# q and k projected once, their halves exchanged by SBUF transfers, and a reordered first retention chunk

### Which function is being tuned?

```python
h = rmsnorm(x, norm_mix_pre[l])
proj = h @ w_in[l].astype(dt)
(q, k, v, g_ret, sc_b, sc_c, sc_x, cf_a, cf_b, gate_logits) = jnp.split(proj, split_idx, axis=-1)
qh = rotary(q.reshape(B, S, 4, 64), pos)
kh = rotary(k.reshape(B, S, 4, 64), pos) * (64 ** -0.5)
o = head_groupnorm(retention_chunkwise(qh, kh, vh))      # chunks of 128 tokens
y_ret = (jax.nn.silu(g_ret) * o) @ w_ret_out[l]
...
def rotary(x, pos):                                      # half = 32
    x1, x2 = x[..., :half], x[..., half:]
    return jnp.concatenate([x1 * cos - x2 * sin, x2 * cos + x1 * sin], axis=-1)
```

### What does the change do?

The projection of q and of k is made once, with 256 columns each. ScalarE copies the result to SBUF in f32 (PR), four transfers by SyncE write it with the 32-row halves exchanged (PX), and VectorE multiplies PR by the cosine, PX by the sine and adds, each pass over 128x1024. The first 512 tokens of k and q come ahead of the retention, with transposes of late tiles and the first cf projection between them; the second 512 tokens come inside chunk 0. The table of convolution taps (cf_taps) moves from ahead of the retention to behind chunk 2 on VectorE. In each chunk the statistics come ahead of the state update. The first loads are reordered: four tiles of x before the rotation table and the other four, the identity apart from the other constants, weight loads from GpSimd between the roots of the tiles instead of ahead of them.

```diff
 def weight_blocks():
-    blocks = [("q", 8, 512), ("k", 8, 512), ("v", 8, 512), ("g", 8, 512)]
-    blocks += [("cf%d" % j, 8, 256) for j in range(4)]
+    blocks = [("k", 8, 256), ("q", 8, 256), ("cf0", 8, 256), ("v", 8, 512), ("g", 8, 512)]
+    blocks += [("cf%d" % j, 8, 256) for j in range(1, 4)]
...
 # TensorE
-            for s in range(NS):
-                qk(s)
+            for s in range(NS):
+                qk(s, "k", 0)
+                transposes(s, "m", 6 if s > 0 else 4)
+                qk(s, "q", 0)
+                if s == 0:
+                    transposes(s, "m", 5)
+                cf_front(s, 0, 0)
+                for t in range(7 if s > 0 else 6, 8):
+                    transposes(s, "m", t)
                 ret(s)
...
+            def qk(s, which, pt):
+                ...
+                for c in range(2):
+                    for kc in range(8):
+                        t = pe.e.matmul(PS[:, b + c, :], lhsT=W[:, kc, c * 128:(c + 1) * 128],
+                                        rhs=HT[:, kc, pt * 512:(pt + 1) * 512], start=kc == 0, stop=kc == 7)
...
-                cf_front(s, 0, 0)
                 for i in range(8):
-                    ret_front(s, i)
-                    if i < 7:
+                    ret_vg(s, i)
+                    if i == 0:
+                        cf_front(s, 0, 1)
+                        qk(s, "k", 1)
+                    ret_scores(s, i)
+                    if i == 0:
+                        qk(s, "q", 1)
+                    elif i < 7:
                         cf_front(s, (i + 1) // 2, (i + 1) % 2)
...
 # ScalarE
+            def qk(s, which, pt):
+                ...
+                act.e.activation(out=PR[0 if which == "k" else 1], in_=PS[:, b:b + 2, :], func=AF.Copy).then_inc(qk_act.h, qk_act.inc(key))
...
 # VectorE
+            def cosine(s, which, pt):
+                ...
+                dve.wait_ge(px_in[w], (s, pt))
+                dve.e.tensor_tensor(out=PR[w], in0=PR[w], in1=ROPE[pt][:, 0, :].unsqueeze(1).to_broadcast([128, 2, 512]), op=ALU.mult
+                                    ).then_inc(qk_dve.h, qk_dve.inc(key + (0,)))
+            def sine(s, which, pt):
+                ...
+                dve.e.tensor_tensor(out=PX[w], in0=PX[w], in1=ROPE[pt][:, 1, :].unsqueeze(1).to_broadcast([128, 2, 512]), op=ALU.mult
+                                    ).then_inc(qk_dve.h, qk_dve.inc(key + (1,)))
+                dve.e.tensor_tensor(out=dst[:, :, cols], in0=PR[w], in1=PX[w], op=ALU.add
+                                    ).then_inc(qk_dve.h, qk_dve.inc((s, "rope", which, pt)))
+                if which == "q":
+                    dve.e.tensor_tensor(out=QXT[:, :, cols].rearrange("p c (r n) -> p c r n", n=128),
+                                        in0=QT[:, :, cols].rearrange("p c (r n) -> p c r n", n=128),
+                                        in1=xi.unsqueeze(2).to_broadcast([128, 2, 4, 128]), op=ALU.mult
+                                        ).then_inc(qk_dve.h, qk_dve.inc((s, "qx", pt)))
...
-                qk(s)
-                cf_taps(s)
+                cosine(s, "k", 0)
+                sine(s, "k", 0)
                 cf_front(s, 0, 0)
+                cosine(s, "q", 0)
+                sine(s, "q", 0)
                 for i in range(8):
+                    if i == 0:
+                        cf_front(s, 0, 1)
                     ret_front(s, i)
                     if i >= 1:
                         ret_norm(s, i - 1)
-                    if i < 7:
+                    if 1 <= i < 7:
                         cf_front(s, (i + 1) // 2, (i + 1) % 2)
                     ret_state(s, i)
+                    if i == 0:
+                        cosine(s, "k", 1)
+                        sine(s, "k", 1)
+                        cosine(s, "q", 1)
+                        sine(s, "q", 1)
...
+                    elif i == 2:
+                        cf_taps(s)
...
 # GpSimd, at the start
-            for b in range(4):
-                if b > 0:
-                    pool.wait_ge(x_in[3 if b == 1 else 7], 0)
-                load(b)
-                loaded[0] += 1
-            load_after(-1)
             for t in range(8):
+                if t == 0 or t >= 2:
+                    load_after(-1, 1)
                 root_x((0, "m", t))
+            load_after(-1)
...
 # SyncE
-            sp.e.dma_start(out=CST[:], in_=cst_d).then_inc(cst_in.h, cst_in.inc("cst", 16))
-            for t in range(1, 8):
+            sp.e.dma_start(out=ident_f, in_=cst_d[:, C_ID:C_ID + 128]).then_inc(id_in.h, id_in.inc("id", 16))
+            for t in range(1, 4):
                 x_load(0, t)
             rope(0, 0)
+            for t in range(4, 8):
+                x_load(0, t)
+            sp.e.dma_start(out=CST[:, C_DM:], in_=cst_d[:, C_DM:]).then_inc(cst_in.h, cst_in.inc("cst", 16))
             rope(0, 1)
...
+            def exchange(s, which, pt):
+                w = 0 if which == "k" else 1
+                sp.wait_ge(qk_act, (s, which, pt))
+                for r in range(4):
+                    sp.e.dma_start(out=PX[w][(r ^ 1) * 32:(r ^ 1) * 32 + 32], in_=PR[w][r * 32:(r + 1) * 32]
+                                   ).then_inc(px_in[w].h, px_in[w].inc((s, pt), 16))
```

More of the change, by code:

```diff
@@ L49, in prep_layer_stream @@
     w_in = np.asarray(inp["w_in"][l], dtype=np.float32)
-    perm = np.array([h * 64 + (i + 32) % 64 for h in range(4) for i in range(64)])
-    q = w_in[:, 0:256]
-    k = w_in[:, 256:512]
     parts = {}
-    parts["q"] = np.concatenate([q, q[:, perm]], axis=1)
-    parts["k"] = np.concatenate([k, k[:, perm]], axis=1)
+    parts["q"] = w_in[:, 0:256]
+    parts["k"] = w_in[:, 256:512]
     parts["v"] = w_in[:, 512:1024]
@@ L262, in build @@
     ROPE = [place(66, [2, 512], F32), place(36, [2, 512], F32)]
-    T1, T2 = [place(40 + 2 * i, [512], F32) for i in range(2)], [place(44 + 2 * i, [512], F32) for i in range(2)]
+    PR, PX = [place(40 + 4 * i, [2, 512], F32) for i in range(2)], [place(8 + 4 * i, [2, 512], F32) for i in range(2)]
     CX, SB = [place(48 + 2 * i, [512], F32) for i in range(2)], [place(48 + 2 * i, [512], F32) for i in range(2)]
@@ L318, in build @@
     with nc.cleanup_on_exit():
-        cst_in, pv_in, wd_in = Sem(nc, "cst_in"), Sem(nc, "pv_in"), Sem(nc, "wd_in")
+        id_in, cst_in, pv_in, wd_in = Sem(nc, "id_in"), Sem(nc, "cst_in"), Sem(nc, "pv_in"), Sem(nc, "wd_in")
         gpost_in, gpre_in = Sem(nc, "gpost_in"), Sem(nc, "gpre_in")
@@ L326, in build @@
         sh_in = [Sem(nc, "sh_in%d" % i) for i in range(4)]
+        px_in = [Sem(nc, "px_in%d" % i) for i in range(2)]
         pre_mm, qk_mm, ret_mm, sc_mm = Sem(nc, "pre_mm"), Sem(nc, "qk_mm"), Sem(nc, "ret_mm"), Sem(nc, "sc_mm")
         cf_mm, ln_mm, mrg_mm, y_mm, up_mm = Sem(nc, "cf_mm"), Sem(nc, "ln_mm"), Sem(nc, "mrg_mm"), Sem(nc, "y_mm"), Sem(nc, "up_mm")
-        pre_act, ret_act, sc_act, cf_act = Sem(nc, "pre_act"), Sem(nc, "ret_act"), Sem(nc, "sc_act"), Sem(nc, "cf_act")
+        pre_act, qk_act, ret_act, sc_act, cf_act = Sem(nc, "pre_act"), Sem(nc, "qk_act"), Sem(nc, "ret_act"), Sem(nc, "sc_act"), Sem(nc, "cf_act")
         ln_pool, ln_act, mrg_act, post_act, up_act = Sem(nc, "ln_pool"), Sem(nc, "ln_act"), Sem(nc, "mrg_act"), Sem(nc, "post_act"), Sem(nc, "up_act")
@@ L339, in build @@
         pre_pool, post_pool, ret_pool, up_pool = Sem(nc, "pre_pool"), Sem(nc, "post_pool"), Sem(nc, "ret_pool"), Sem(nc, "up_pool")
-        sems = [cst_in, pv_in, wd_in, gpost_in, gpre_in, *x_in, *rope_in, *ring_in, *out_sent, *sh_in,
+        sems = [id_in, cst_in, pv_in, wd_in, gpost_in, gpre_in, *x_in, *rope_in, *ring_in, *out_sent, *sh_in, *px_in,
                 pre_mm, qk_mm, ret_mm, sc_mm, cf_mm, ln_mm, mrg_mm, y_mm, up_mm,
-                pre_act, ret_act, sc_act, cf_act, ln_act, mrg_act, post_act, up_act,
+                pre_act, qk_act, ret_act, sc_act, cf_act, ln_act, mrg_act, post_act, up_act,
                 cst_dve, pre_dve, qk_dve, ret_dve, sc_dve, cf_dve, ln_dve, mrg_dve, post_dve, up_dve,
@@ L383, in transposes, with ret_vg @@
                 tr.then_inc(pre_mm.h, pre_mm.inc(k))
[L385 to L411, removed]
+            def qk(s, which, pt):
+                W = ring(s, which)
+                block_ready(s, which)
+                ht_ready(s, "m", pt * 4 + 3)
+                key = (s, which, pt)
+                b, free = banks.take(("qk",) + key, qk_act, key, 2)
+                for f in free:
+                    pe.wait_ge(*f)
+                for c in range(2):
+                    for kc in range(8):
+                        t = pe.e.matmul(PS[:, b + c, :], lhsT=W[:, kc, c * 128:(c + 1) * 128],
+                                        rhs=HT[:, kc, pt * 512:(pt + 1) * 512], start=kc == 0, stop=kc == 7)
+                t.then_inc(qk_mm.h, qk_mm.inc(key))
+                if pt == 1:
+                    qk_mm.note(("block", block_no[(s, which)]))
+            def ret_vg(s, i):
                 tok = slice(i * 128, (i + 1) * 128)
```

(134 more changed lines are left out.)

### What did one profiled run look like?

One profiled execution on the slowest core, in us unless ns is written; L12 is line 12 of the kernel. 1 busy time (PEld: TensorE's weight loads), 2 busy tenths in 40 slices (PEclk: granted clock), 3 DMA queues, 4 the chain that ended last, 5 costly groups with the idle time before them and its releaser, 6 DMA issues.

```text
span 2313.5 us, 33078 instructions; the slowest of 8 cores (2301.3 to 2313.5 us)
## 1 busy us (share of the span) xinstructions
PE 2201.7 (95%) x11608; PEld 1017.5 (44%) x11608; DVE 1296.0 (56%) x1980; ACT 843.2 (36%) x1289; POOL 551.6 (24%) x649
## 2 busy tenths in 40 slices
PE   1999999999999999999989999999999999999998
PEld 0444444444444444444434444444444444444443
DVE  1653447774564545777355354577736634467752
ACT  2153225443235323544213532354422452244431
POOL 1111004443211101444210110244421111044420
PEclk9999999999999999999999999999999999999999
DMA  7334444862135343674233534277513253337611
GB/s 188 74 68 88 80 78 88 142 115 48 37 75 103 72 76 71 119 132 91 97 114 75 108 62 82 55 136 127 94 19 73 67 106 70 73 64 145 106 33 55
DMA packets 53506, 202.75 MB, mean 88 GB/s; under 512 B 8544, under 2 KB 8544, under 8 KB 46176
## 3 DMA queue, kind: packets, MB, share of 16 engines
q0 software_dynamic: 31680, 153.11, 36.7%
q1 hardware_dynamic: 21664, 47.53, 6.8%
HBM read 328.07 MB, written 8.39 MB: 145 GB/s over the span
## 4 chain that ended last, share of the span: by engine, by line
PE 83%; DVE 7%; issue 3%; ACT 3%; DMA 2%; POOL 1%; SPq 0%; DVEq 0%; ACTq 0%; POOLq 0%
PE PS L646 24%; PE PS L597 14%; PE PS L695 13%; PE PS L517 7%; PE PS L609 7%; PE PS L401 4%; PE PS L625 4%; PE PS L551 3%; DMA X<-x 1%; ACT arena L770 1%; PE PS L420 1%; PE PS L426 1%; DVE RS L977 1%; PE PS L566 1%; PE PS L381 1%
## 5 line engine op out<-in xcount | busy, mean ns | idle before, releaser
L646 PE MATMUL PS<-HT,RING 128*128 128x512 bf16 x2816 | 614.4, 380 | 12.4 <-ACT HT L741 5.1
L646 PEld LDWEIGHTS PS<-HT,RING 128*128 128x128 bf16 x2816 | 275.3, 98 | 344.9 <-issue 19.4
L597 PE MATMUL PS<-HT,RING 128*128 128x512 bf16 x1536 | 362.9, 379 | 0.0
L695 PE MATMUL PS<-arena 128*128 128x512 bf16 x1408 | 307.0, 379 | 0.0
L847 ACT ACTIVATE arena<-PS,PVt 128x1024 f32<-128x1024 f32 x176 | 195.8, 1114 | 301.8 <-PE PS L646 301.8
L1124 DVE SCALAR_TENSOR_TENSOR arena<-PS,PVt,arena 128x1023 f32<-128x1023 f32 x176 | 225.7, 1283 | 122.4 <-ACT FH L849 70.9
L1275 POOL TENSOR_TENSOR arena<-arena 128x1024 bf16<-128x1024 f32 x88 | 207.3, 2356 | 355.9 <-DVE arena L1132 180.6
L1088 DVE SCALAR_TENSOR_TENSOR arena<-arena,PS 128x512 f32<-128x512 f32 x192 | 131.9, 687 | 254.9 <-PE PS L609 237.8
L1200 POOL DMA_DIRECT2D RING<-wst x176 | 99.6, 570 | 672.5 <-PE PS L609 462.8
L837 ACT ACTIVATE arena<-PS 128x512 f32<-128x512 f32 x192 | 113.7, 597 | 357.1 <-PE PS L597 347.3
L1127 DVE SCALAR_TENSOR_TENSOR arena<-PS,PVt,arena 128x1022 f32<-128x1022 f32 x176 | 225.5, 1281 | 19.4 <-DVE arena L1124 1.4
(11 more groups left out here) (100 smaller groups left out, 2131.0 us busy)
## 6 DMA issues: line engine op xcount, KB each, us to landing
RING<-wst POOLq DMA_DIRECT2D x104, 512.0 KB, 6.7
RING<-wst POOLq DMA_DIRECT2D x32, 1152.0 KB, 9.3
RING<-wst POOLq DMA_DIRECT2D x24, 1024.0 KB, 8.6
arena<-wst POOLq DMA_DIRECT2D x44, 512.0 KB, 8.2
arena<-arena SPq DMA_DIRECT2D x256, 65.8 KB, 2.0
RING<-wst POOLq DMA_DIRECT2D x16, 768.0 KB, 14.4
X<-x SPq DMA_DIRECT2D x16, 512.0 KB, 5.1
out<-X SPq DMA_DIRECT2D x16, 512.0 KB, 2.6
```

The lines of the kernel that those rows point to most:

```text
L597: t = pe.e.matmul(PS[:, b, :], lhsT=Wg[:, kc, br * 128:(br + 1) * 128], rhs=HT[:, kc, sl], start=kc == 0, stop=kc == 7)
L646: u = pe.e.matmul(PS[:, at[gv] + pt, :], lhsT=W[:, kc, gv * 128:(gv + 1) * 128], rhs=HT[:, kc, pt * 512:(pt + 1) * 512], start=kc == 0, st ...
L695: y = pe.e.matmul(PS[:, b + h, :], lhsT=ACTT[:, kc, t * 128:(t + 1) * 128], rhs=WD[:, kc, h * 512:(h + 1) * 512], start=kc == 0, stop=kc = ...
```

### How fast was the old version?

| | before |
|---|---|
| time, median of 3 | 2314.87 us |
| the profiled execution's own time | 2315.01 us |
| its span, slowest core (4) | 2313.5 us |
| spans of the eight cores | 2301.3 to 2313.5 us |
| granted TensorE clock, share of full | 0.994 to 0.997 |
| busy: PE / DVE / ACT / POOL | 2201.7 / 1296.0 / 843.2 / 551.6 us |
| share of the chain that ended last: PE / DVE / ACT / DMA | 83% / 7% / 3% / 2% |

### Faster or slower?

The kernel needs nearly the same time, 0.23% more.

The changed kernel took 2322.38 us (median of 8 runs; before 2315.05 us, median of 8), a ratio of 1.0023 with a 95% interval of 1.0012 to 1.0033: slower by a quarter of a per cent, where 2253 us had been forecast. In some executions of either kernel the cores of one die run at a lower clock and the time is some per cent longer, so each median given here counts all runs and each ratio only the undisturbed ones (medians 2320.1 us after, 2314.9 us before). The profiled execution took 2320.96 us, with spans of 2295.3 to 2319.4 us over the eight cores. Before they were 2301.3 to 2313.5 us. The mean core did not move (2307.1 us before, 2306.6 us after); the cores lie further apart, and the slowest one sets the time.

What follows compares the result with a forecast made beforehand. The prediction took TensorE, busy 95% of the span, to bound the kernel. Its terms, 57 + 5 + 22 + 10 - 36 = 58 us, gave 2257 us; with stalls partly hidden it said 2253 us, between 2230 and 2280.

Steps and rivals of the forecast that it cites:

- VectorE's block makes TensorE stall some 7 us in chunk 0, the taps another 2: Retention chunks: VectorE's rotation passes stall TensorE 7 us, taps behind chunk 2 another 2; 36 us lost in four stages.
- The start gains 22 us: Kernel start: with reordered loads the first projection begins near 30 us instead of 57.3; after some give-back, 22 us gained.
- priced an exchange at 2 to 3 us: Rotation of q and k: the exchange before the last four VectorE passes in chunk 0 lands in 2 to 3 us.
- Statistics ahead of the state recover 10 us: Retention chunks: the output product's 3.2 us wait a stage for the normalisation is nearly all recovered, 10 us in four stages.
- The projection is halved as counted: Projection of q and k: half of its 114.6 us on TensorE goes, so 57 us leave the path.
- The 5 us of waits for transposed tiles: Projection of q and k: most of its 6.9 us of waits for transposed tiles goes too, say 5 us.
- The exchanges in competition with weight loads could land in 20 us: Chunk 0 and start: exchanges land in 20 us or more, each stage stalls another 18, about 2345 us; slower had chance 0.03.

### Why was the prediction wrong?

**The cause of the outcome.** The change removes 57 us of TensorE's work, and the whole of it was lost again, mainly by VectorE's order in the retention chunks. VectorE makes the seven rotation passes of the second 512 tokens (8.6 us) in one block between chunk 0's state and chunk 1's masks, and the four tap passes (4.6 us) in one block behind chunk 2. TensorE waits 7.7 us for the one and 4.5 us for the other in each stage, 48.7 us in all, and the granted clock falls to 1.2 GHz at each of these eight waits. With the same passes made one at a time, nothing else changed, the kernel took 2265.7 us instead of 2322.4, the waits were 12.2 us and the clock 0.99. So the two blocks cost 57 us, as much as the halved projection had given.

**The step that failed most: "VectorE's block makes TensorE stall some 7 us in chunk 0, the taps another 2", 36 us in four stages.** The mechanism was right and the price too low: these waits and the clock behind them cost some 67 us (49 of waits, about 18 of clock). The first wait was 7.7 us. The second was 4.5 us, not 2: a likely reason is that four passes between two chunks find little free time on VectorE, which is busy for two thirds of the chunks already (42.4 of 64.0 us in stage 1 of the kernel before). That makes 49 us for 36.

**Not counted at all: the clock.** In the stage 1 chunks the clock was 0.92 with the blocks and 1.00 with the passes spread. From the first v projection to the convolution the median core took 13.7, 13.0, 14.1 and 13.4 us more in the four stages with the blocks than without, 54.2 us. The waits explain 48.7 - 12.2 = 36.5 of them. The remaining 18 us, some 4 a stage, go with the lower clock. Counted directly, TensorE worked for 39.6 us at half rate at the eight waits of the slowest core, which by this estimate cost half of that, 20 us. The Trainium skill, "TensorE: Matmul & The Clock Gate", section "HAM oscillation — how this bites in real kernels", describes this for waits for a DMA: a wait in mid-kernel puts the array back to half rate, and the next tile starts slow. The trace agrees, for a wait for another engine: behind the 7.7 us wait eight 128x512 matmuls took 2.67 us where the next eight took 1.73. Waits of up to 1.2 us, of which the kernel before had 16, did not do it.

**"The start gains 22 us": it gained 22 us and lost about as much inside stage 0.** This step failed next. The first projection did begin 22.3 us sooner on the median core (53.5 to 31.2). But stage 0 then took 143.2 us instead of 122.8, though it had 14 us less work: 34.7 us more than the 108.5 that this would have left, of which 13.5 are its share of the blocks and the clock, and 21 remain. The prediction priced an exchange at 2 to 3 us, from the median of 2.0 us that transfers within SBUF had over the whole kernel before. Those of the later stages indeed took 2.3 us (median); the first was issued while the DMA engines were 96% busy, and landed after 18.3 us. VectorE, in order, stood before the rotation of k, and with it the eviction that frees a bank for v: TensorE waited 18.8 us. With the transfers left out stage 0 was 11.8 us shorter. With that one eviction put ahead of the rotation, the kernel was 8 us faster: 15.4 us of the wait went, and 8.9 us came back at the first readers of the rotated k and q. The other 9 of the 21 us no run isolates; even without the transfers v waited 1.6 to 9.0 us on the eight cores, behind a VectorE that on the slowest core had stood idle for 5.2 us for the load of the constants. The Trainium skill, "DMA: Bandwidth & Descriptors", section "Queues, rings and completion order", says that transfers issued by SyncE share one ring on each of the 16 DMA engines, consumed in order. That fits a transfer landing behind SyncE's loads of constants and tables; no run separates this order from plain competition with the weight loads, which took 63% of the DMA engines' time from 30 to 60 us where SyncE's own transfers took 33%.

**"Statistics ahead of the state recover 10 us": the term exists, the slowest core gets little of it.** Moved alone in the kernel before, this took away all 12.1 us of small waits. The mean of the eight cores fell by 8.3 us, the slowest core by 4.3, and the time by nothing that can be told (2314.7 against 2316.9 us, ratio 0.9969 to 1.0001). On the slowest core the convolution then waited 10.6 us for the transfers that bring its shifted inputs, a wait that did not exist before. In the changed kernel the same wait is 2.0 to 14.6 us, different on each core: the core with 2.0 us has a span of 2295.3 us, those with 14.3 and 14.6 us have 2316.1 and 2319.4. It goes with the wider spread of the cores, by which the mean core stands still (2307.1 to 2306.6 us) and the slowest is 6 us later.

**Right, or better than said.** The projection is halved as counted. Stage 2's cf projection waited 6.4 to 10.8 us for weights before, and this wait is gone on all cores, a gain that the prediction didn't see: stage 2 is 7 us shorter, while stages 1 and 3 are about 4 us longer. The 5 us of waits for transposed tiles were not recovered: the projection now waits 5.1 us where it waited 6.9, mostly for ScalarE's copy of the projection before it.

**"The exchanges in competition with weight loads could land in 20 us": named as the risk, and it held in the start alone.** There the first one took 18.3 us. In the chunks VectorE never waited for them: without transfers the output product waited 50.2 us, with them 48.7.

Taken together, for the mean of the eight cores: 57 us of work, 22 of start and 8 of weight waits on the one side, 87 us. On the other 37 us more of chunk waits (48.7 - 12.1), 18 by the clock behind them, 21 in stage 0, and 8 of waits for the convolution's copies: 84 us. That leaves a gain of 3 us where the mean core gained 0.5, and on the slowest core, with 14.6 us of waits for copies, nothing. The estimate is good to a few us: it mixes medians, means and single cores, and some of the convolution's waits lie in the 21 us too.

### What carries over to other kernels?

Work that moves into a loop must be weighed against the free time of its engine per turn, and placed in pieces no longer than that: eleven passes of 1.2 us cost 57 us as two blocks, and one at a time they left only 12 us of small waits, as many as the kernel before had. Price each wait of TensorE of several microseconds with the lower clock behind it, here by about a third more (18 on 49 us). For a transfer, take the time it has in the stretch where it will run, and ask what stands behind it in the order of the engine that waits; and where cores differ, look for the gain on the slowest one.

### What did the runs show of the hardware?

- The clock of TensorE fell to 1.2 GHz during waits of 4.5 and 7.7 us in the chunks, and not at waits of 0.9 to 1.2 us. In the profile eight matmuls of 128x512 take 1.73 us at the upper level, 3.1 to 3.6 us mostly or wholly at the lower one.
- SBUF transfers of 128 KB, issued four at a time, land in 2.3 us (median); in the first exchange, while the DMA engines are 96% busy, it took up to 18.3 us.
- The eight cores of one execution, with the same program, had between 2.0 and 14.6 us of one wait for transfers, while their waits of the output product for ScalarE agreed within 0.2 us (48.7 to 48.9).
